# Latent attention of a two-block model: value products in two visits of eight heads, fillers moved

### Which function is being tuned?

```python
def mla_mixer(h, positions, w_in, q_g, kv_g, w_uq, w_ukv, w_out):
    cq, ckv, kr = jnp.split(h @ w_in, [Q_LORA, Q_LORA + KV_LORA], axis=-1)
    q = (rms_norm(cq, q_g) @ w_uq).reshape(bsz, seq, C_HEADS, C_NOPE + C_ROPE)
    kv = (rms_norm(ckv, kv_g) @ w_ukv).reshape(bsz, seq, C_HEADS, C_NOPE + C_V)
    ...
    v = kv[..., C_NOPE:]
    def attend(qblk):
        s = jnp.einsum("bqhd,bkhd->bhqk", qblk, kf, preferred_element_type=jnp.float32) * scale
        pr = jax.nn.softmax(s, axis=-1)
        return jnp.einsum("bhqk,bkhd->bqhd", pr.astype(v.dtype), v)
    ...
    return o @ w_out
```

### What does the change do?

The value products of the latent heads come in two visits of eight heads, after the turning of heads 7 and 15, not in four visits of four; the turned probabilities get ten buffers, four of them in `xn`, not six. The second half of the last value product (`c_values(1, 1)`) moves from step 1 to step 4, its copy on ScalarE is cut in two, and query transposes 4 and 6 move from steps 4 and 7 to steps 3 and 6. In steps 2 and 3 ScalarE exponentiates ahead of its copy. Filling products stand in steps 12 to 18, one each but two in step 16; those of the third output piece come behind the heads. Quarters of weight parts and the parts of the mixed heads get other steps.

```diff
--- before.py
+++ after.py
@@ -86,8 +86,10 @@
 DIRECT = (T_CMIX, T_2MIX)
 
 QF_BANKS = (0, 1, 0, 1, 0, 1, 0, 1)
-LO_AT = {4: (0,), 5: (1,), 6: (2, 3), 8: (4,), 9: (5,), 10: (6, 7), 12: (8,), 13: (9,), 14: (10, 11)}
-QF_STEPS = {0: 2, 1: 3, 3: 4, 5: 5, 7: 6, 8: 7}
+LO_AT = {4: (0,), 5: (1,), 8: (2,), 9: (3,), 10: (4, 5), 11: (6,), 13: (7, 8), 14: (9,), 15: (10, 11)}
+C_VISITS = {7: 0, 15: 8}
+C_FILLS = {12: (0,), 13: (1,), 14: (2,), 15: (3,), 16: (4, 5), 17: (6,), 18: (7,)}
+QF_STEPS = {0: 2, 1: 3, 3: 4, 5: 5, 6: 6, 8: 7}
 
 LATENT_Q, LATENT_KV = ((0,), (1, 2)), (3, 4)
 LATENT_AT = ((4, 0), (5, 0), (5, S), (4, S), (5, 0))
@@ -283,6 +285,10 @@
         def probT_of(h):
             m = h % 6
             return (g_act, g_mul)[m // 2][:, m % 2, :] if m < 4 else (g_act, g_mul)[m % 2][:, 2, :]
+
+        def probT_c(h):
+            m = h % 10
+            return probT_of(m) if m < 6 else xn[:, (m - 6) // 2, (m - 6) % 2 * 2 * S:((m - 6) % 2 + 1) * 2 * S]
 
         nmax2 = c2(2, H2)
         psm2 = c2(2, H2)
@@ -394,6 +400,7 @@
         evac_k2 = sem("evac_k2")
         evac_vc = sem("evac_vc")
         evac_vc1 = sem("evac_vc1")
+        v_made = sem("v_made")
         evac_q = sem("evac_q")
         q_roped = sem("q_roped")
         qf_turned = sem("qf_turned")
@@ -1092,26 +1099,30 @@
 
             def copy_pc(h):
                 act.wait_ge(at_pt[0], h + 1)
-                if h >= 6:
-                    act.wait_ge(at_pv[0], h - 5)
-                act.activation(probT_of(h), bank(2 + h % 2), ACT.Copy).then_inc(at_ptsb[0], 1)
+                if h >= 10:
+                    act.wait_ge(at_pv[0], h - 9)
+                act.activation(probT_c(h), bank(2 + h % 2), ACT.Copy).then_inc(at_ptsb[0], 1)
 
             for i in range(C_H + 2):
+                if i in (2, 3):
+                    exp_c(i)
                 if i >= 2:
                     copy_pc(i - 2)
-                if i < C_H:
+                if i < C_H and i not in (2, 3):
                     exp_c(i)
                 if QF_STEPS.get(i, 0) % 2:
                     qf_out(QF_STEPS[i])
                 if i == 1:
+                    act.wait_ge(v_made, 1)
+                    act.activation(v_tok[:, 0, 512:], bank(4), ACT.Copy).then_inc(evac_vc1, 1)
+                if i == 5:
                     act.wait_ge(piece_used, P_UKV + 2)
-                    for half in range(TB):
-                        ins = act.activation(v_tok[:, half, 512:], bank(4 + half), ACT.Copy)
-                    ins.then_inc(evac_vc1, 1)
-                if 6 <= i < 10:
-                    hi_quarter(P_COUT + 2, i - 6)
-                if i % 4 == 2 and i >= 6 and i < C_H:
-                    mix_hi(T_CMIX, i // 4 - 1, at_pv[0], 4 + (i // 4 - 1) % 2)
+                    act.activation(v_tok[:, 1, 512:], bank(5), ACT.Copy).then_inc(evac_vc1, 1)
+                if 7 <= i < 11:
+                    hi_quarter(P_COUT + 2, i - 7)
+                if i in (10, 11):
+                    mix_hi(T_CMIX, i - 10, at_pv[0], i - 6)
+            mix_hi(T_CMIX, 2, at_pv[0], 4)
             mix_hi(T_CMIX, 3, at_pv[0], 5)
             for j in range(3):
                 hi(P_COUT + j + RING)
@@ -1762,12 +1773,13 @@
                     normalise(h, 0, psm, pinv, [prob[:, h % 3, qb * S:(qb + 1) * S] for qb in range(2)])
                 if i == 2:
                     head_max(i)
-                if i in (0, 6, 7):
-                    qf_out({0: 2, 6: 4, 7: 6}[i])
-                if i % 4 == 3 and i >= 7:
-                    mix_lo(T_CMIX, (i - 7) // 4, 4 + (i - 7) // 4 % 2)
+                if i in (0, 4, 7):
+                    qf_out({0: 2, 4: 4, 7: 6}[i])
+                if i in (11, 12):
+                    mix_lo(T_CMIX, i - 11, i - 7)
                 for c in LO_AT.get(i, ()):
                     lo_quarter(P_COUT + c // 4, c % 4)
+            mix_lo(T_CMIX, 2, 4)
             mix_lo(T_CMIX, 3, 5)
             for j in range(2):
                 lo(P_COUT + j + RING)
@@ -2621,7 +2633,7 @@
                         ins = c_values(0, tb)
                     ins.then_inc(piece_used, 1)
                 else:
-                    c_values(1, 0)
+                    c_values(1, 0).then_inc(v_made, 1)
 
             pe.wait_ge(kfT_rope, 16)
 
@@ -2652,27 +2664,28 @@
 
             def c_pv(h):
 
-                if h % 4 != 3:
+                if h not in C_VISITS:
                     return
+                h0 = C_VISITS[h]
                 pe.wait_ge(at_ptsb[0], h + 1)
-                if h == 3:
-                    pe.wait_ge(evac_vc1, 1)
-                if h >= 8:
-                    h_wait(T_CMIX, 2 * (h // 4 - 2))
-                for pair in (h - 3, h - 1):
+                if h0 == 0:
+                    pe.wait_ge(evac_vc1, 2)
+                if h0 == 8:
+                    h_wait(T_CMIX, 2)
+                for pair in range(h0, h, 2):
                     c0 = (pair // 2 % 2) * S
                     for kb in range(2):
                         for g in (pair, pair + 1):
                             rows = slice(C_V * (g % 2), C_V * (g % 2 + 1))
                             ins = pe.matmul(psum[rows, 4 + g // 4 % 2, c0:c0 + S],
                                             v_tok[:, kb, g * C_V:(g + 1) * C_V],
-                                            probT_of(g)[:, kb * S:(kb + 1) * S], start=kb == 0, stop=kb == 1)
+                                            probT_c(g)[:, kb * S:(kb + 1) * S], start=kb == 0, stop=kb == 1)
                             if kb:
                                 ins.then_inc(at_pv[0], 1)
 
             def c_late(i):
 
-                if i in QF_STEPS and i != 3:
+                if i in QF_STEPS:
                     qf_wait(QF_STEPS[i] - 2)
                     qf_turn(QF_STEPS[i])
 
@@ -2688,37 +2701,35 @@
 
             def c_fill(i):
 
-
-                if i < 9:
-                    return
-                j, q = (i - 9) // 4, (i - 9) % 4
-                if q == 0:
-                    mixed_wait(P_COUT, T_CMIX, j)
-                if i == 9:
-                    qf_wait(6)
-                if i == 11:
-                    qf_wait(7)
-                if j < 2:
+                for n in C_FILLS.get(i, ()):
+                    j, q = n // 4, n % 4
+                    if q == 0:
+                        mixed_wait(P_COUT, T_CMIX, j)
+                    if n == 0:
+                        qf_wait(6)
+                    if n == 2:
+                        qf_wait(7)
                     c_out(j, 0, q // 2, (q % 2,))
-                else:
-                    c_out(j, 0, q)
 
             for i in range(C_H + 3):
                 if i < C_H:
                     c_scores(i)
                 c_fill(i)
-                if i == 4:
-                    qf_turn(4)
                 if 0 <= i - 2 < C_H:
                     c_turn(i - 2)
                 if 0 <= i - 3 < C_H:
                     c_pv(i - 3)
                 c_late(i)
-                if i == 1:
+                if i == 4:
                     c_values(1, 1).then_inc(piece_used, 1)
-            for j in range(3):
+            for j in range(2):
                 c_out(j, 1, 0)
                 c_out(j, 1, 1).then_inc(piece_used, 1)
+            mixed_wait(P_COUT, T_CMIX, 2)
+            c_out(2, 0, 0)
+            c_out(2, 0, 1)
+            c_out(2, 1, 0)
+            c_out(2, 1, 1).then_inc(piece_used, 1)
             mixed_wait(P_COUT, T_CMIX, 3)
             out_seam(mixed(T_CMIX, 3), (P_COUT + 3) % RING, X_AT["ffn1"])
             ffn(P_FFN1, FC, T_FFN1, X_AT["ffn1"], X_AT["fin"])
```

### Where does the old version spend its time?

How to read it: one execution, slowest core, us unless ns; L and a number is a source line. 1 busy time by engine, 2 the same in 40 slices (tenths; PEclk the granted TensorE clock), 3 DMA queues, 4 the chain that set the end, 5 groups by cost and what they waited for, 6 DMA issues and landing times.

```text
span 868.5 us, 12185 instructions
## 1 busy us (share of the span) xinstructions
PE 860.1 (99%) x4716; PEld 738.8 (85%) x4716; DVE 622.5 (72%) x785; ACT 452.0 (52%) x622; POOL 81.0 (9%) x114
## 2 busy tenths in 40 slices
PE   8999999999999999999999999999999999999997
PEld 8988888888888988778888888888887888888886
DVE  6899877766666678857666666676876876676675
ACT  5697554444444588745444444355865744534432
POOL 3484110000000020011000000020000200000000
PEclk9999999999999999999999999999999999999999
DMA  9665456465555362376655555556343456555541
GB/s 302 221 212 194 120 171 223 166 211 189 188 190 192 115 201 89 104 245 210 201 193 192 192 191 193 193 159 223 115 155 125 152 178 204 194 197 190 193 146 48
DMA packets 98392, 155.84 MB, mean 179 GB/s; under 512 B 4143, under 2 KB 73420, under 8 KB 98348
## 3 DMA queue, kind: packets, MB, share of 16 engines
q1 hardware_dynamic: 95644, 149.37, 51.6%
q0 software_dynamic: 1648, 5.80, 2.2%
q10 hardware_dynamic: 1056, 0.07, 0.1%
HBM read 153.62 MB, written 1.09 MB: 178 GB/s over the span
## 4 chain that ended last, share of the span: by engine, by line
PE 98%; DMA 1%; ACT 1%; DVE 0%; SPq 0%; issue 0%; DVEq 0%; ACTq 0%
PE psum L2126 21%; PE psum L2020 16%; PE psum L2021 16%; PE psum L2022 16%; PE psum L2132 11%; PE psum L2112 3%; PE psum L2115 2%; PE psum L2636 1%; PE psum L2667 1%; PE psum L2041 1%; PE psum L2079 1%; PE psum L2084 1%; PE psum L2649 1%; PE psum L2080 1%; PE psum L2749 1%; PE psum L2402 1%
## 5 line engine op out<-in xcount | busy, mean ns | idle before, releaser
L1313 DVE TENSOR_TENSOR w_lo<-raw,w_hi 128x2048 fp32r<-128x2048 f32 (+3 forms) x116 | 259.5, 2247 | 78.8 <-ACT w_hi L803 39.2
L2126 PE MATMUL psum<-h_both,w_hi 128*128 128x512 f32 x800 | 190.0, 389 | 0.0
L2126 PEld LDWEIGHTS psum<-h_both,w_hi 128*128 128x128 f32 x800 | 149.3, 188 | 30.4
L785 ACT ACTIVATE w_hi<-raw 128x2048 fp32r<-128x2048 f32 (+2 forms) x70 | 127.6, 1835 | 35.3 <-PE psum L2022 23.3
L2020 PE MATMUL psum<-w_hi,g_hi 128*128 128x512 f32 x368 | 144.6, 393 | 0.0
L2021 PE MATMUL psum<-w_lo,g_hi 128*128 128x512 f32 x368 | 143.7, 391 | 0.0
L2022 PE MATMUL psum<-w_hi,g_lo 128*128 128x512 f32 x368 | 143.3, 389 | 0.0
L803 ACT ACTIVATE w_hi<-raw 128x2048 fp32r<-128x2048 f32 x66 | 125.8, 1911 | 23.9 <-PE psum L2022 23.9
L2132 PEld LDWEIGHTS psum<-h_both,w_lo 128*128 128x128 f32 x800 | 102.7, 191 | 4.0
L978 ACT ACTIVATE g_hi<-g_mul 128x512 fp32r<-128x512 f32 x32 | 20.3, 633 | 162.7 <-DVE g_mul L1628 162.7
L2132 PE MATMUL psum<-h_both,w_lo 128*128 128x256 f32 x800 | 103.9, 283 | 0.0
(11 more groups left out here) (315 smaller groups left out, 1094.6 us busy)
## 6 DMA issues: line engine op xcount, KB each, us to landing
raw<-in_ffn_w SPq DMA_DIRECT2D x64, 1024.0 KB, 5.3
raw<-in_w_qkv SPq DMA_DIRECT2D x12, 1024.0 KB, 5.1
raw<-in_ab_w_in SPq DMA_DIRECT2D x11, 1024.0 KB, 6.2
raw<-in_w_gate SPq DMA_DIRECT2D x11, 1024.0 KB, 5.3
raw<-in_w_up SPq DMA_DIRECT2D x11, 1024.0 KB, 5.5
raw<-in_w_down SPq DMA_DIRECT2D x11, 1024.0 KB, 5.8
raw<-in_ab_w_out SPq DMA_DIRECT2D x4, 1024.0 KB, 4.8
raw<-in_c_w_out SPq DMA_DIRECT2D x4, 1024.0 KB, 6.6
```

Source lines behind the costliest of these rows:

```text
L785: ins = act.activation(dst, src, ACT.Copy)
L1313: ins = dve.tensor_tensor(dst, src, high, ALU.subtract)
L2126: pe.matmul(bank(b + f), wh[:, k, f * P:(f + 1) * P], h_both[:, k, :, :].rearrange("p u s -> p (u s)"), start=k == 0, stop=False, skip_gro ...
```

### What were the times without the change?

| | |
|---|---|
| Time, median of 3 runs | 871.22 us (870.97 to 871.27) |
| The profiled execution's own time | 870.3 us |
| Its span | 868.5 us |
| TensorE busy, share of the span | 860.1 us, 99% |
| VectorE busy | 622.5 us, 72% |
| ScalarE busy | 452.0 us, 52% |
| Granted TensorE clock, mean | 1.0 |
| The chain that ended last | TensorE 98% |

### What was expected?

TensorE was taken to bound the kernel where the change acts, with little room on ScalarE and VectorE. Terms 0.5 + 0.9 + 0.9 + 0.3 - 0.4 - 0.4 = +1.8 us on 871.2 gave 873.0 us, range 871.2 to 874.6.

### Faster or slower?

Change in run time: +0.27%.

The changed kernel takes 873.17 us (median of 12 runs, 872.85 to 873.72); the kernel before, beside it, 871.02 us (870.53 to 871.62). The ratio is 1.0027, 95% interval 1.0019 to 1.0034: 2.15 us slower, about 1.7 to 3.0 us by the interval.

What follows compares the result with a forecast made beforehand.

Steps and rivals of the forecast that it cites:

- The wait ahead of the first filling product: Step 12: the filling product needs VectorE's low part, made in step 11 behind maximum and normalisation; 0.9 us of TensorE waiting.
- The last normalisation: Step 15: two low quarters stand ahead of the last normalisation; 0.3 us added.
- Steps 5 to 9: No filling products there, while ScalarE still copies, exponentiates and casts quarters; about 0.9 us more waiting.
- Steps 2 and 3: 0.5 us more waiting, as step 1 loses its filling value product; the earlier 0.39 us exponential wait should shrink.
- The two visits saved: Two visits of four heads spared: products stay, only the turnaround goes, 0.2 us a visit, 0.4 us in all.
- The other side: Two-head pipeline and step 10's long visit absorb waits of steps 2 to 9; only step 12's 0.9 us remains; 870.7 us.

### Why was the prediction right, and where its terms were off?

The main cause (steps are the i of the loop over heads): two visits of eight heads can give the first finished heads only in step 10, so the filling products (those of the output projection, which had filled TensorE from step 9) start in step 12. That takes the filler out of steps 9 to 11, and TensorE waits there, and behind, for ScalarE and VectorE. From the scores of head 0 to the first product of the next feed-forward layer, TensorE's waits as the profile marks them rose from 0.39 to 2.46 us, and that stretch grew from 57.23 to 59.66 us; everything behind it took 477.8 us in both kernels. The visits and the later fillers alone, with the value product and the query transposes left where they had been, cost 2.26 us (interval 1.4 to 3.0), as much as the whole change (2.15). That run has the new places of the weights' quarters too, and later fillers without longer visits were not run; that the fillers and not the longer visits cost the time rests on the visits' own times, below, and on where TensorE waits.

- **The forecast** was +1.8 us by its sum and 873.0 us as the time; measured were +2.15 and 873.17 us. It said that TensorE bounds this stretch and that the other engines have little room, so that a step without a filling product shows their pace. That held for steps 7 to 10 (1.52 us of waiting), though not for steps 5 and 6 (3.49 us for 3.50 of work): the busy time of every engine stayed within 1.1 us, and the loss is waiting. By the starts of TensorE's products the 2.43 us of the stretch are 0.55 up to the scores of step 5 (forecast 0.1 net), about 1.0 from there to the visit in step 10 (forecast 0.9), about 1.2 behind that (0.9 and 0.3), less 0.3 for the visits (0.4). So the mechanism was right, and the term that was mis-sized most is the first. The chances were 0.50 for slower by over 0.2% and 0.44 for less than that either way; the ratio of 1.0027 (1.0019 to 1.0034) lies just past that line.
- **The wait ahead of the first filling product** was forecast at 0.9 us; the profile marks 0.85, and by starts it is 1.20 (the product stands 1.88 us behind its step's scores, in the next steps 0.68). VectorE makes the low part of the mixed heads behind the maximum and the normalisation of step 11; from those scores to the low part there are 3.2 us in both traces. VectorE had stood idle for 2.28 us just before, for the last 1.52 of them with the high part ready. With the low part made in that idle time the wait was gone, the stretch 0.56 us shorter, and the kernel 1.73 us above the kernel before.
- **The last normalisation** behind two low quarters was forecast to cost 0.3 us, and the turning of head 15 waited 0.30. What the prediction didn't say: the two waits hang together. From the maximum of step 11 to the last normalisation VectorE was busy for 12.06 of 12.30 us. Taking away the first wait alone let the second grow from 0.30 to 0.58 us; only with four quarters moved behind the last normalisation did both go, and the kernel stood 1.01 us above the kernel before.
- **Steps 5 to 9** were forecast at 0.9 us more waiting, an estimate without a sum (and with a step's scores at 0.96 us, from a row behind a visit, where most take 0.87). From the scores of step 5 to the visit in step 10 waiting rose from about 0.5 to 1.5 us. About half of that 1.0 lies in step 10 (0.10 us of waiting before, 0.58 now), outside the steps named, so the near hit is in part luck. All of the 1.5 us stand between the scores of step 7 and that visit: 7.20 us for 5.68 us of work, 1.52 us of waiting, of which the trace marks 0.59 and the rest lies in gaps of 0.1 to 0.2 us. With copies and quarters moved out of these steps, on top of the two moves on VectorE told above, 0.60 us went, 0.92 stayed, and the kernel took 871.45 us, 0.74 above the kernel before (interval -0.2 to +1.5); what makes the 0.92 was not isolated by a run.
- **Steps 2 and 3** were forecast at 0.5 us more, less the 0.39 that was to shrink, 0.1 in all. This is the term that was too small. The waits are now 0.19 us in step 2 and 0.53 in step 4, 0.33 more than before: the wait of 0.39 us didn't shrink, it grew, since TensorE was free for those scores 0.30 us sooner and the exponential came only 0.16 us sooner. With short gaps the same work took 0.55 us longer. On the whole kernel undoing this early part gained nothing: the visits with later fillers took 2.26 us without it and 2.15 with it, the same within the intervals. Alone, with its copy early enough, it measured 0.74 us, which its interval (-0.3 to +1.4) doesn't tell from nothing; in the profiled execution the stretch was 0.74 us longer.
- **The two visits saved** were put at 0.4 us. The products took 4 x 1.88 = 7.52 us in four visits and 2 x 3.61 = 7.22 in two: 0.3 us. So the long visit isn't dearer by itself.
- **The other side** (870.7 us, the long visit absorbs the waits of steps 2 to 9) failed: the waits of steps 2 to 9 stood ahead of the visit and stayed. The visit of 3.61 us in step 10 let ScalarE and VectorE catch up, but VectorE, its quarters done, had nothing that it could do next in its program, and was idle for 2.28 us.

The Trainium skill, "Perfetto Trace Analysis", section "Optimization Strategy", advises to interleave stretches of a kernel that are limited by different engines. This trace agrees from the other end: pulling them apart, steps without filling products first and filled steps behind, went with 2.15 us more.

### What carries over to other kernels?

When products are batched into fewer, longer visits, ask what the first short visit had made ready, and when: here three steps of fillers for the saturated engine hung on it, worth more than the 0.3 us of turnaround saved. In a loop whose engines are balanced, look for an idle stretch on a helper engine just before a wait on it; the operation that is waited for may only stand too late in its program. And before counting a wait as a gain, check whether its engine is busy without a break to the next wait: then only work taken out of it counts (here 0.56 us of the stretch, with a wait of 0.85 us gone).

### What did the runs show of the hardware?

A wait that the profile puts down to "issue" (0.85 us ahead of the first filling product) was a wait for VectorE: it vanished when only VectorE's program was changed. And a stretch of 6.60 us in which the profile marks no wait of TensorE still held 0.9 us of short gaps (the run with work moved out of steps 7 to 10), seen only by comparing starts with the sum of the work, since matmul ends are modelled. For the same reason the marked 0.85 us were 1.20 by starts.
